# Decay differences of a gated linear attention moved between engines, in a two-layer diffusion backbone

## The diff under test

The four subtractions of each level leave VectorE's stream and are issued by GpSimd, one level after the other, with the waits that `diff` had. Each now signals `gla_level`, for which ScalarE's `exps` waits. VectorE keeps `factors` and `keep`, and no longer waits for `gla_att` before `factors`.

```diff
-                    gla_diff=2 + LEVELS, gla_exp=4 + LEVELS, gla_fac=4 + LEVELS, gla_sg=nq,
+                    gla_diff=2, gla_level=4 * LEVELS, gla_exp=4 + LEVELS, gla_fac=4 + LEVELS, gla_sg=nq,
@@ GpSimd, after its four loads
+                    pool.wait_ge(S["gla_ready"], at("gla_ready", 1))
+                    nq, v = q_tiles(l), nc.gpsimd
+                    for lv in range(LEVELS):
+                        if lv == 1:
+                            pool.wait_ge(S["gla_kT"], at("gla_kT", 6))
+                        if lv >= 2:
+                            pool.wait_ge(S["gla_att"], at("gla_att", lv))
...
+                        v.tensor_tensor(q5[:, :, :, 1, :], inc[0][:, :, :, 1, :], mid[0], ALU.subtract)\
+                            .then_inc(S["gla_level"], 1)
+                        v.tensor_tensor(k5[:, :, :, 0, :], mid[0], inc[0][:, :, :, 0, :], ALU.subtract)\
+                            .then_inc(S["gla_level"], 1)
+                        v.tensor_tensor(q5[:, :, :, 0, :], mid[1], exc[1][:, :, :, 0, :], ALU.subtract)\
+                            .then_inc(S["gla_level"], 1)
+                        v.tensor_tensor(k5[:, :, :, 1, :], exc[1][:, :, :, 1, :], mid[1], ALU.subtract)\
+                            .then_inc(S["gla_level"], 1)
@@ ScalarE
                     def exps(lv):
-                        act.wait_ge(S["gla_diff"], at("gla_diff", 3 + lv))
+                        act.wait_ge(S["gla_level"], at("gla_level", 4 * lv + 4))
@@ VectorE
-                    diff(0)
...
                     for lv in range(LEVELS):
-                        if lv + 1 < LEVELS:
-                            if lv == 0:
-                                dve.wait_ge(S["gla_kT"], at("gla_kT", 6))
-                            else:
-                                dve.wait_ge(S["gla_att"], at("gla_att", lv + 1))
-                            diff(lv + 1)
                         if lv >= 1:
                             factors(lv)
                         keep(lv)
```

More of the change, by code:

```diff
@@ L532, in _, with halves @@
                     pool.dma_start(g["w2"], t["wa2"][l][:, hp, :, :]).then_inc(S["arena_in"], 16)
+                    pool.wait_ge(S["gla_ready"], at("gla_ready", 1))
[5 more added lines that the diff above has]
+                            pool.wait_ge(S["gla_att"], at("gla_att", lv))
+                        hf = 1 << lv
+                        eq, ek = g["E"][lv % 2]
+                        nb, m = P // (2 * hf), 2 * nq
+                        def halves(z):
+                            return z.rearrange("p m (b s e) -> p m b s e", s=2, e=hf)
+                        lists = [g["P"][d][:, 0:m * PADW].rearrange("p (m i) -> p m i", i=PADW) for d in range(2)]
+                        inc = [halves(lists[d][:, :, 1:PADW]) for d in range(2)]
+                        exc = [halves(lists[d][:, :, 0:P]) for d in range(2)]
+                        mid = [exc[d][:, :, :, 1, 0:1].broadcast_to([P, m, nb, hf]) for d in range(2)]
+                        q5 = halves(eq[:, 0:nq, :, :].rearrange("p t h i -> p (t h) i"))
+                        k5 = halves(ek[:, 0:nq, :, :].rearrange("p t h i -> p (t h) i"))
+                        v.tensor_tensor(q5[:, :, :, 1, :], inc[0][:, :, :, 1, :], mid[0], ALU.subtract)\
[6 more added lines that the diff above has]
+                            .then_inc(S["gla_level"], 1)
                 elif kind == "expert":
```

## What the kernel has to compute

```python
def _gla_decay(a, w2, b):
    z = (a @ w2 + b).astype(jnp.float32)
    return _heads(jax.nn.log_sigmoid(z) / C_GATE_TAU, C_HEADS)
...
    def step(s, inp):
        qc, kc, vc, lac = inp
        b = jnp.cumsum(lac, axis=2)
        diff = jnp.where(causal, b[:, :, :, None, :] - b[:, :, None, :, :], 0.0)
        decay = jnp.where(causal, jnp.exp(diff), 0.0)
        att = jnp.einsum('bhid,bhjd,bhijd->bhij', qc, kc, decay)
        o = jnp.einsum('bhij,bhjv->bhiv', att, vc) + jnp.einsum('bhid,bhdv->bhiv', qc * jnp.exp(b), s)
...
        return s_new, o
```

## Baseline

| | |
|---|---|
| median of three runs | 3847.49 us (3844.01 to 3850.39) |
| the profiled execution's own time | 3852.3 us |
| span in the profile | 3850.5 us |
| TensorE busy (matmuls) | 3124.9 us, 81% |
| VectorE busy | 1966.9 us, 51% |
| ScalarE busy | 783.5 us, 20% |
| GpSimd busy | 901.2 us, 23% |
| mean granted clock of TensorE | 0.96 |

### One profiled run, no edit

How to read it: one execution, slowest core, us unless ns; L and a number is a source line. 1 busy time by engine, 2 the same in 40 slices (tenths; PEclk the granted TensorE clock), 3 DMA queues, 4 the chain that set the end, 5 groups by cost and what they waited for, 6 DMA issues and landing times. The chain is left out here.

```text
span 3850.5 us, 28574 instructions
## 1 busy us (share of the span) xinstructions
PE 3124.9 (81%) x9562; PEld 1537.3 (40%) x9562; DVE 1966.9 (51%) x4458; ACT 783.5 (20%) x2116; POOL 901.2 (23%) x826
## 2 busy tenths in 40 slices
PE   5989898999796777777777777698998986777776
PEld 3444545444452222222222222344557772222222
DVE  1365534011236676666767665444442146676754
ACT  1245332100211111111111111133332021111111
POOL 0010000000004444444444444101000004444443
PEclk8989999999898999999999999899999998999999
DMA  5112423221209999999999999512533419999998
GB/s 194 34 36 80 175 101 109 82 89 58 69 1 399 421 421 421 413 421 416 412 418 411 421 409 419 237 57 71 206 119 103 143 66 375 421 420 420 411 421 333
DMA packets 226888, 985.58 MB, mean 256 GB/s; under 512 B 18882, under 2 KB 71028, under 8 KB 128436
## 3 DMA queue, kind: packets, MB, share of 16 engines
q0 software_dynamic: 113792, 815.86, 51.7%
q1 hardware_dynamic: 110928, 167.26, 13.0%
q10 hardware_dynamic: 2020, 0.62, 0.1%
HBM read 982.64 MB, written 1.05 MB: 255 GB/s over the span
## 5 line engine op out<-in xcount | busy, mean ns | idle before, releaser
L954 PE MATMUL banks<-ring,arena 128*128 128x512 f32 x1840 | 869.9, 618 | 290.3 <-ACT arena L1285 290.3
L954 PE MATMUL banks<-arena 128*128 128x512 f32 x1232 | 577.1, 612 | 232.7 <-ACT arena L1285 232.5
L1783 DVE SCALAR_TENSOR_TENSOR arena<-ring,arena 128x1024 f32<-128x1024 f32 x460 | 560.3, 1225 | 382.4 <-DMA ring<-in_peer_uv,arena 379.5
L546 POOL DMA_INDIRECT arena<-in_peer_uv,arena x308 | 347.1, 1127 | 1476.9 <-DVEq L1815 1051.8
L546 POOL DMA_INDIRECT ring<-in_peer_uv,arena x460 | 520.8, 1132 | 625.1 <-PE banks L954 604.6
L954 PEld LDWEIGHTS banks<-ring,arena 128*128 128x128 f32 x1840 | 340.0, 194 | 819.1 <-ACT arena L1285 466.6
L1285 ACT ACTIVATE arena<-ident,arena 128x128 f32<-128x128 f32 x768 | 266.3, 394 | 1598.3 <-DVE arena L1790 1598.3
L616 PE MATMUL banks<-hT,ring 128*128 128x512 f32 (+1 forms) x1536 | 531.1, 500 | 2.8 <-ACTq L1289 2.8
L1783 DVE SCALAR_TENSOR_TENSOR arena<-arena 128x1024 f32<-128x1024 f32 x308 | 374.9, 1225 | 268.6 <-DMA arena<-in_peer_uv,arena 266.6
L954 PEld LDWEIGHTS banks<-arena 128*128 128x128 f32 x1232 | 225.4, 192 | 581.8 <-ACT arena L1285 315.5
L616 PEld LDWEIGHTS banks<-hT,ring 128*128 128x128 f32 x1536 | 293.3, 193 | 217.7 <-issue 195.2
(11 more groups left out here) (218 smaller groups left out, 2680.2 us busy)
## 6 DMA issues: line engine op xcount, KB each, us to landing
ring<-in_w_mod SPq DMA_DIRECT2D x24, 2048.0 KB, 9.2
ring<-in_w_in SPq DMA_DIRECT2D x34, 1024.0 KB, 5.4
ring<-in_w_in SPq DMA_DIRECT2D x16, 2048.0 KB, 8.1
ring<-in_w_pq SPq DMA_DIRECT2D x8, 2048.0 KB, 8.4
ring<-in_w_oc SPq DMA_DIRECT2D x8, 1024.0 KB, 7.9
ring<-in_w_out SPq DMA_DIRECT2D x4, 2048.0 KB, 7.9
ring<-in_peer_uv,arena POOLq DMA_INDIRECT x460, 13.7
arena<-in_peer_uv,arena POOLq DMA_INDIRECT x308, 13.6
```

Of the source, the lines that this page charges most:

```text
L546: pool.indirect_dma_start(out=e["rows"][g % R], out_offset=None, in_=table, in_offset=bass.IndirectOffsetOnAxis(ap=e["idx"][:, i, k % PK:k ...
L954: last = nc.tensor.matmul(bank[i % 2 + 2 * c][:, :], e["diag"][:, g % DB, :], e["rows"][g % R][:, D + 512 * c:D + 512 * (c + 1)], start=(k ...
L1783: v.scalar_tensor_tensor(out=e["junk"][:, g % 2, :], in0=e["rows"][g % R][:, 0:D], scalar=1.0, in1=e["tok"][:, i, :], op0=ALU.mult, op1=AL ...
```

## A guess before measuring

TensorE was taken to set the pace in the four linear-attention stages, with about 26 us winnable at most. Waits won of 7, 3 and 3 us, less 2 to 3 us for disturbance, gave 10 us: 3837 us, between 3826 and 3857.

## Timing with the edit

The kernel needs nearly the same time, 0.18% less.

Over 20 runs each, the kernel took 3841.57 us (3835.84 to 3848.33) after the change and 3849.06 us (3844.01 to 3854.15) before it: ratio 0.9982, 95% interval 0.9975 to 0.9988, about 7 us faster. A second measurement of the change gave 3841.07 us against 3847.75 us, ratio 0.9981 (0.9972 to 0.9990). The gain is small but real.

A forecast was written before the change was run, and what follows sets the result against it.

The forecast's parts named there:

- One level's wait before as four subtractions of 0.69 us and two multiplications of 1.22 us, 4.9 us with signals: TensorE's wait per level before the change: subtractions and multiplications queued one behind the other on VectorE, 4.9 us.
- A GpSimd subtraction at 1.2 us, with 0.8 us as a floor: Estimate for 512 elements with two inputs, 4.8 us per level; floor scaled from a 205 ns memset of 128 elements.
- The feared 2.5 us: Strongest opposing case: a strided 512-element GpSimd subtraction takes 2.5 us or more, GpSimd exceeds the levels' pace, time near 3862 us.
- The chain over two buffers, a mean gap of 3.9 us instead of 4.9: Over two levels: GpSimd subtractions, two exponentials, two multiplications, 9.9 us, less TensorE's 2.1 us; mean gap 3.9 us.
- 3 forecast: Waits of TensorE won in the last stage, second of layer 1: 3 us; nothing in the stage before.
- 7 us and 3 us of waits won in layer 0: TensorE's waits won in the two linear-attention stages of layer 0: 7 us and 3 us.
- 2 to 3 us given back because GpSimd and VectorE disturb each other: If the two engines disturb each other's operands, 2 to 3 us of the waits won go back.

## Afterwards

### Why the prediction was right, and where its steps missed

The forecast was 10 us faster, 3837 us, counted from the 3847.49 us of three runs; over 20 runs each, 3841.57 us were measured against 3849.06 us, 7.5 us faster (ratio 0.9982, 0.9975 to 0.9988). The time lies in the forecast range of 3826 to 3857 us. The likeliest of the three outcomes, faster by over 0.2%, was given 0.54 and narrowly missed: 0.18% is within 0.2%, which was given 0.28.

Main cause: VectorE's multiplications of a level (`factors`) stood, in VectorE's order, behind a wait for TensorE and the four subtractions of the next level. The change takes the subtractions out of that order, so in layer 0 nearly all multiplications are ready before TensorE asks for them. Waits of TensorE for them fell from 14.7 to 0.9 us in layer 0, and the four stretches in which the levels are computed from 185.6 to 176.8 us together.

- **That the levels shorten by the order, not by the work taken off VectorE**: shown. With GpSimd subtracting, but VectorE held in the old order, the kernel took 3865.53 us against 3846.56 us before (ratio 1.0045), and the levels took 17 us more. With the subtractions left on VectorE and only the order changed, the levels shrank to 175.1 and 175.4 us in two traces, more than with the change. But that kernel as a whole won only 2 to 4 us (3844.60 against 3846.56 us, ratio 0.9991; 3844.66 against 3847.75 us, ratio 0.9990), so the order alone doesn't account for the whole gain at the end.
- **One level's wait before as four subtractions of 0.69 us and two multiplications of 1.22 us, 4.9 us with signals**: the waits were 4.9 us at the longest, but these durations add up to 5.2 us. The instructions overlap at their ends: from start to start it is 0.60 and 1.14 us, 4.7 us in all.
- **A GpSimd subtraction at 1.2 us, with 0.8 us as a floor**: it took 1.04 us undisturbed for 512 elements per partition and 0.61 us for 256, so 4.1 us per level instead of the 4.8 forecast, and about 2.0 us where it met a multiplication. The floor was none: it scaled a memset of 128 elements (205 ns) by four, fixed part included, and a memset of 512 elements took 0.53 us. The feared 2.5 us didn't come.
- **The chain over two buffers, a mean gap of 3.9 us instead of 4.9**: right in kind in the last stage only, where four waits of 2.80 us (11.2 us) turned into two of 5.02 and 3.75 us, and the stretch lost 3.1 us, 3 forecast. In layer 0, for which the 3.9 us were worked out, the chain was almost wholly hidden: 0.9 us of waits for the multiplications were left, where the forecast left about 4.7.
- **7 us and 3 us of waits won in layer 0**: this is the step that missed. The stretches lost 3.7 and 1.7 us. The waits for the multiplications went, more than forecast, but the sum treated TensorE as if nothing else could hold it. Waits for the modulation weights rose from 4.7 to 9.4 us and those for ScalarE's copy of the modulation product from 2.1 to 7.3 us. The weights' ring has three slots, and the load in question is issued when a projection frees one. Before, it was issued at 600.6 us and its product began 10.4 us later without a wait; after, it was issued at 593.3 us and TensorE stood before the product 3.5 us later, so it waited 4.70 us. No run issued the load earlier. ScalarE's copy stands behind exponentials that wait for the subtractions. Which engine subtracts matters less: with only the order changed, and GpSimd idle, the same two waits were 9.6 and 5.9 us. With the copy put ahead of the exponentials its waits fell to 2.1 us, but the waits for the multiplications rose to 10.4 us and the time was 3842.05 us: the wait had changed its name, and nothing was regained.
- **2 to 3 us given back because GpSimd and VectorE disturb each other**: they do. Multiplications of 1.22 us took up to 2.08 us beside a subtraction, 1.50 us on average in the second stage of layer 0. With GpSimd writing zeros instead of subtracting they were back at 1.22 us and the kernel took 3835.99 us, 5 to 6 us less than with the change. That run also halves GpSimd's own time and changes the numbers that TensorE multiplies, so how much of the 5 to 6 us is the disturbance stays open.
- **Not forecast: TensorE's clock outside the levels.** Between the stages of layer 0 the change won 2.7 us, with a granted clock of 1.00 instead of 0.97: the 32 matmuls of the first projection there took 14.0 us, against 16.2 us before, when its first 3 us ran at a granted clock of 0.50 (1.2 GHz). From the levels of layer 0 to those of layer 1 it lost 4.5 us, of which 2.3 us lie in the projections right after the levels (clock 0.98 instead of 0.99) and most of the rest in the expert stage (0.97 instead of 0.98). In the traces this loss goes with the shorter levels and not with GpSimd: where the levels of the second stage of layer 0 took as long as before or longer (56.6 and 63.1 us), the stretch behind them took 2130.8 and 2131.0 us, and in the six traces where they took 47.3 to 52.9 us it took 2133.1 to 2136.0 us. Why is open. That 8.7 us won in the levels ended as 7.5 us is in part luck, since what the clock gave and took outside them was in no forecast.

Open is why the change ends 3.5 us ahead of the order alone (3841.57 and 3841.07 us against 3844.60 and 3844.66 us), although its levels are 1.5 us longer. The traces place the difference at the clock outside the levels: 1.7 us between the stages of layer 0 (96.33 against 98.03 us) and 2.4 to 3.0 us behind the last level, where the same 24 matmuls took 5.45 us with the change and 7.99 us with the order alone. In the order alone TensorE had waited 3.2, 1.9, 1.9 and 1.8 us, each ahead of a single level, in the change 5.0 and 3.8 us, each ahead of a pair. Single levels alone don't explain it: before the change TensorE waited four times 2.80 us, three of the waits followed by a single level, and the 24 matmuls took 5.45 us as well. Nor does a pair right ahead of them: with GpSimd subtracting and VectorE in the old order a pair stood there, behind four waits of 3.9 to 4.0 us, and they took 7.30 us. What the clock answers to here was not tested.

### What to carry to other kernels

Before work is moved to a slower engine, look whether the wait comes from the work or from what stands behind it in an in-order stream; here two blocks exchanged won 2 to 4 us of some 7 with no second engine, and the move without the new order lost 17 us or more. Then read, for every wait that is to go, which wait comes second there: here a load into a small ring and a copy behind the producer's chain inherited 9.9 of 13.8 us. A kernel that ends on TensorE also needs its stages after the change compared by granted clock, because a few us won in a stage may be returned in the next one, as 4.5 of 8.7 us were here.

### What the hardware showed

A GpSimd subtraction and a VectorE multiplication, each with both operands in SBUF, take turns. Timeline of the kernel after, where they meet and right behind it:

```profile
581.36 1.08 POOL L556 TENSOR_TENSOR arena<-arena 128x512 f32<-128x512 f32 x1
581.49 2.04 DVE L1638 TENSOR_TENSOR arena<-arena 128x1024 f32<-128x1024 f32 x1 [5.11 <-ACT arena L1198]
...
582.40 2.04 POOL L558 TENSOR_TENSOR arena<-arena 128x512 f32<-128x512 f32 x1
583.45 2.08 DVE L1639 TENSOR_TENSOR arena<-arena 128x1024 f32<-128x1024 f32 x1
...
586.81 1.23 DVE L1638 TENSOR_TENSOR arena<-arena 128x1024 f32<-128x1024 f32 x1
```

2.04 us is close to the sum of the two alone, 1.14 us from one multiplication's start to the next and 1.00 us from one subtraction's start to the next: each waits for the other to finish. With a memset of GpSimd in place of each subtraction the multiplications stayed at 1.22 us. The Trainium skill, page "SBUF — State Buffer", section "Who interferes with whom", says that a VectorE instruction with two SBUF inputs contends with a GpSimd instruction that reads SBUF and not with one that only writes, and calls it an exclusive lock; the trace agrees on all three.

The subtraction's 1.04 us for 512 and 0.61 us for 256 elements make 1.7 ns per element and a fixed 0.18 us. The Trainium skill, page "GPSIMD Engine Reference", section "Elementwise — side-by-side cycle accounting", gives about 2.6 cycles per element at 1.2 GHz for two inputs, which makes 2.2 ns per element and 1.1 us for 512 as an estimate. The measured instruction, one of whose inputs is a column broadcast along the row, took less, 1.7 ns per element and 1.04 us for 512, and the measurement decides here.
